# Small attention products of two heads issued in turns on the two halves of the array, and stick-breaking queries padded with zero rows

**Trace summary.** How to read it: one execution, slowest core, us unless ns; L and a number is a source line. 1 busy time by engine, 2 the same in 40 slices (tenths; PEclk the granted TensorE clock), 3 DMA queues, 4 the chain that set the end, 5 groups by cost and what they waited for, 6 DMA issues and landing times.

```text
span 2336.4 us, 43274 instructions
## 1 busy us (share of the span) xinstructions
PE 2263.3 (97%) x17490; PEld 2137.9 (92%) x17490; DVE 1513.9 (65%) x2590; ACT 1221.3 (52%) x2063; POOL 304.9 (13%) x285
## 2 busy tenths in 40 slices
PE   7999999899999999998999999999999999999998
PEld 7888888899988888898999999988999999988998
DVE  5764666788467546667984765666665665687664
ACT  4554445666445544556664544445544544565443
POOL 1000202200010002021001221000220121122221
PEclk9998999999999989999999999999999999999999
DMA  7332433455553325345555555433555555434554
GB/s 233 100 109 82 142 118 120 139 172 173 179 161 100 108 82 144 117 132 176 189 183 180 162 183 187 155 109 121 193 183 187 183 188 183 162 118 146 189 183 134
DMA packets 97815, 356.61 MB, mean 153 GB/s; under 512 B 10848, under 2 KB 12000, under 8 KB 97488
## 3 DMA queue, kind: packets, MB, share of 16 engines
q1 hardware_dynamic: 95328, 342.47, 45.5%
q0 software_dynamic: 2000, 10.38, 1.6%
q10 hardware_dynamic: 288, 0.99, 0.1%
HBM read 352.68 MB, written 1.12 MB: 151 GB/s over the span
## 4 chain that ended last, share of the span: by engine, by line
PE 87%; DVE 7%; ACT 3%; issue 1%; DMA 0%; POOL 0%; SPq 0%; DVEq 0%; ACTq 0%; POOLq 0%
PE pd L1184 26%; PE pd L1190 25%; PE pd L1187 25%; DVE wlo L2025 2%; PE pd L1322 2%; PE ps L1290 1%; DVE xl L2035 1%; PE pt L1301 1%; ACT whi L1593 1%; PE ps L1263 1%; PE ps L1278 1%; PE pd L1414 1%; PE pd L1409 1%; DVE h L2071 1%; DVE u L2064 1%
## 5 line engine op out<-in xcount | busy, mean ns | idle before, releaser
L1184 PE MATMUL pd<-xh,whi 128*128 128x256 f32 (+2 forms) x3584 | 1058.5, 295 | 21.5 <-issue 10.2
L1593 ACT ACTIVATE whi<-raw 128x1024 fp32r<-128x1024 f32 x650 | 685.1, 1055 | 719.6 <-PE pd L1190 705.1
L1187 PE MATMUL pd<-xl,whi 128*128 128x256 f32 (+2 forms) x3584 | 1027.9, 287 | 11.1 <-DVE xl L2035 10.4
L1190 PE MATMUL pd<-xh,wlo 128*128 128x256 f32 (+2 forms) x3584 | 1026.2, 286 | 1.0 <-DVE wlo L2025 1.0
L2025 DVE TENSOR_TENSOR wlo<-raw,whi 128x1024 fp32r<-128x1024 f32 x650 | 808.9, 1245 | 314.4 <-ACT whi L1593 312.6
L1184 PEld LDWEIGHTS pd<-xh,whi 128*128 128x128 f32 x3584 | 684.7, 191 | 60.0 <-issue 45.6
L1187 PEld LDWEIGHTS pd<-xl,whi 128*128 128x128 f32 x3584 | 684.0, 191 | 18.0 <-DVE xl L2035 14.9
L1190 PEld LDWEIGHTS pd<-xh,wlo 128*128 128x128 f32 x3584 | 685.4, 191 | 2.2 <-DVE wlo L2025 2.1
L1190 PE MATMUL pd<-ah,wlo 128*128 128x256 f32 (+1 forms) x1056 | 298.9, 283 | 0.0
L1187 PE MATMUL pd<-al,whi 128*128 128x256 f32 (+1 forms) x1056 | 297.8, 282 | 0.0
L1184 PE MATMUL pd<-ah,whi 128*128 128x256 f32 (+1 forms) x1056 | 297.5, 282 | 0.0
(11 more groups left out here) (317 smaller groups left out, 2597.8 us busy)
## 6 DMA issues: line engine op xcount, KB each, us to landing
raw<-in_w SPq DMA_DIRECT2D x648, 512.0 KB, 3.5
TA<-scr POOLq DMA_DIRECT2D x2, 1392.0 KB, 9.7
C<-in_c POOLq DMA_DIRECT2D x1, 2432.0 KB, 11.7
TD<-scr POOLq DMA_DIRECT2D x2, 1056.0 KB, 7.6
TD<-scr POOLq DMA_DIRECT2D x2, 768.0 KB, 12.4
h<-in_h SPq DMA_DIRECT2D x4, 272.0 KB, 7.3
out<-u SPq DMA_DIRECT2D x8, 128.0 KB, 1.8
C<-in_c POOLq DMA_DIRECT2D x1, 800.0 KB, 5.5
```

Source lines behind the costliest of these rows:

```text
L1184: e.matmul(out, hi, xh, start=begin, stop=False)
L1187: e.matmul(out, hi, xl, start=False, stop=False)
L1190: last = e.matmul(out, lo, xh, start=False, stop=end)
L1593: e.activation(m.whi[c % NSPL][:, 0:n], m.raw[c % NRAW][:, 0:n], ACT.Copy).then_inc(*self.up("ac_hi", ("hi", c)))
```

**Starting point.**

| what | value |
|---|---|
| time, median of 3 (lowest to highest) | 2339.37 us (2337.35 to 2343.75) |
| profiled execution: its own time, its span | 2338.26 us, 2336.4 us |
| mean granted TensorE clock of the profiled execution | 0.984 |
| PE / PEld / DVE / ACT / POOL busy, share of the span | 97% / 92% / 65% / 52% / 13% |
| chain that ended last: PE / DVE / ACT / issue | 87% / 7% / 3% / 1% |
| stick-breaking scores, 16 heads, L1473 and L1474 | 7.8 and 9.5 us busy |
| stick-breaking values, 16 heads, L1488 and L1489 | 7.8 and 4.6 us busy |
| dilated scores, 8 heads, L1474 and L1473 | 4.8 and 3.9 us busy |
| dilated values, 8 heads, L1489 | 3.1 us busy |
| retention scores, 8 heads, L1510 and L1511 | 5.6 and 3.0 us busy |
| retention values, 8 heads, L1489 | 1.6 us busy |
| fourth branch's values, 258 columns (the second layer) | 12.2 us busy |
| dense matmul to dense matmul, start to start, undisturbed | 0.118 us |

**Task.**

```python
# first block, fourth branch (twice: two layers), 8 query heads, T = 272, window 128
def _window_gqa(q, k, v, sink, bias):   # p = softmax(q k^T / 8 + bias, with a sink); o = p v
    ...
# second block, hybrid stage: 8 retention heads and 8 dilated heads, T = 256
scores = jnp.einsum('bhnid,bhnjd->bhnij', qc, kc) * decay_in
inner = jnp.einsum('bhnij,bhnje->bhnie', scores, vc)
...
s = jnp.einsum('...nqd,...nkd->...nqk', qb, kb) * (dh ** -0.5)
p = jnp.exp(s - m)
o = jnp.einsum('...nqk,...nkd->...nqd', p, vb) / den
# second block, stick-breaking stage: 16 heads, T = 256
z = jnp.einsum('bhqd,bhkd->bhqk', q_blk, kf) * (dh ** -0.5)
a = jnp.where(causal, jnp.exp(jax.nn.log_sigmoid(z) + later), 0.0)
return jnp.einsum('bhqk,bhkd->bhqd', a, vf)
```

**Modification.** Five things change. (1) The fourth branch's heads are planned in pairs (`attend_two`), and one step `weigh_two` issues both heads' value products, one matmul of one and one of the other in turns. (2) The dilated and retention scores of two heads are one step, `pair_scores`, in turns over the two halves of the rows. (3) All value products of the second block (`causal_weigh`) are one step for two heads, in turns over the two halves of the columns. (4) A stick-breaking head's queries lie in a tile of their own with the other 64 rows zero, and its score product uses all 128 rows; the zeros are written once by VectorE (`zero_queries`), and the copy of a query tile becomes two VectorE instructions of 64 rows. (5) The plan of the hybrid stage is moved, rings wb and wd grow from 3 to 4 and 5 buffers, odd dilated heads' turned weights are copied by VectorE and not ScalarE, and one copy takes out both dilated heads.

```diff
-        for h in range(8):
-            t = self.attend(("d", l, h), t) + 1.25
-            ends.append(t + 3.5)
+        for n in range(0, 8, 2):
+            t = self.attend_two(l, n, t) + 2.5
+            ends.append(t + 3.2)
...
+    def weigh_two(self, l, i):
+        ...
+        for j in range(3):
+            a = 3 * QT * j + TP - T1
+            for rows, key in zip(ROWS, keys):
+                last = e.matmul(out[rows, 0:n], m.DV[0:QT, j, rows], self.buf("PT", key)[0:QT, a:a + n],
+                                start=j == 0, stop=j == 2)
...
+    def pair_scores(self, kind, p):
+        ...
+        for part in range(2):
+            for rows, key in zip(ROWS, keys):
+                out, q, k = self.buf("s2", key), Q[rows, p, :], K[rows, p, :]
+                if kind == "ret":
+                    at, w, x = ((slice(0, 256), k[:, 0:128], q), (slice(256, 384), k[:, 128:256], q[:, 128:256]))[part]
+                else:
+                    at, w, x = ((slice(0, 128), q[:, 0:128], k[:, 0:128]), (slice(128, 384), q[:, 128:256], k))[part]
+                last = e.matmul(out[:, at], w, x, start=True, stop=True)
...
-    def causal_weigh(self, out, V, h, PT):
-        e, rows = self.e, slice(64 * (h % 2), 64 * (h % 2) + 64)
-        e.matmul(out[rows, 0:T2], V[:, 0, h * 64:h * 64 + 64], PT[:, 0:256], start=True, stop=False)
-        return e.matmul(out[rows, 128:256], V[:, 1, h * 64:h * 64 + 64], PT[:, 256:384], start=False, stop=True)
+    def causal_weigh(self, out, V, p, weights):
+        e = self.e
+        for j in range(2):
+            for r, rows in enumerate(ROWS):
+                c = slice((2 * p + r) * 64, (2 * p + r) * 64 + 64)
+                last = e.matmul(out[rows, 128 * j:256], V[:, j, c], weights[r][:, 256 * j:256 + 128 * j],
+                                start=j == 0, stop=j == 1)
+        return last
...
+    def stick_scores(self, h):
+        e, m, key = self.e, self.m, ("stick", h)
+        out, q, k = self.buf("s2", key), m.SQ[:, h, :], m.SK[:, h // 2, :]
...
+    def zero_queries(self, stage):
+        e, Q = self.e, self.m.SQ.rearrange("p (n r) t -> p n r t", r=2)
+        for s in self.ahead(("used", self.p.final[stage - 1, "down"])):
+            e.wait_ge(*s)
+        for r in range(2):
+            i = e.memset(Q[ROWS[1 - r], :, r, :], 0.0)
...
-         "tb": 6, "s2": 2, "o2": 1, "wb": 3, "wc": 3, "wd": 3, "su": 4}
+         "tb": 6, "s2": 2, "o2": 1, "wb": 4, "wc": 3, "wd": 5, "su": 4}
-        self.SQ, self.SK = sb("SQ", [128, 8, T2]), sb("SK", [128, 8, T2])
+        self.SQ, self.SK = sb("SQ", [128, 16, T2]), sb("SK", [128, 8, T2])
```

More of the change, by code:

```diff
@@ L311, in turn_weigh, with turn, attend_two @@
         kind, l, h = key
-        for i in range(2):
-            self.step("pe", t + 0.55 * i, "turn", key, i)
-            self.step("ac" if i == 0 else "dv", t + 0.55 * i + 0.2, "turned", key, i)
+        self.turn(key, t, 0.55)
         self.step("pe", t + 1.5, "weigh", kind, l, h)
         self.step("ac" if h % 2 else "dv", t + 2.1, "weighed", kind, l, h)
+    def turn(self, key, t, pace):
+        for i in range(2):
+            self.step("pe", t + pace * i, "turn", key, i)
+            self.step("ac" if i == 0 else "dv", t + pace * i + 0.2, "turned", key, i)
+    def attend_two(self, l, n, t):
+        one, two = ("d", l, n), ("d", l, n + 1)
+        t = self.fit(t, ("ps", one, 0, 1.2), ("ps", two, 1.25, 2.45), ("P", one, 0.4, 3.4), ("P", two, 1.65, 4.7),
+                     ("st", one, 0.4, 2.6), ("st", two, 1.65, 3.85), ("PT", one, 2.5, 5.1), ("PT", two, 3.6, 5.1),
+                     ("pt", ("turn", one, 0), 2.4, 2.9), ("pt", ("turn", one, 1), 2.95, 3.45),
+                     ("pt", ("turn", two, 0), 3.65, 4.15), ("pt", ("turn", two, 1), 4.2, 4.7),
+                     ("pd", ("o", "d", l, n // 2), 4.8, 5.8))
+        for i, key in enumerate((one, two)):
+            s = t + 1.25 * i
+            self.step("pe", s, "d_scores", l, n + i)
+            self.step("dv", s + 0.55, "d_max", l, n + i)
+            self.step("ac", s + 1.05, "d_exp", l, n + i)
+            self.step("dv", s + 1.7, "weights", "d", l, n + i)
+            self.turn(key, s + 2.4, 0.55)
+        self.step("pe", t + 4.8, "weigh_two", l, n // 2)
+        self.step("ac" if n % 4 else "dv", t + 5.35, "weighed", "d", l, n // 2)
+        return t
     def mixer(self, l, stage):
@@ L491, in mixer @@
         ends = []
-        for h in range(8):
-            t = self.attend(("d", l, h), t) + 1.25
-            ends.append(t + 3.5)
+        for n in range(0, 8, 2):
+            t = self.attend_two(l, n, t) + 2.5
+            ends.append(t + 3.2)
         for i in range(4):
-            s = max(ends[2 * i + 1], branch[2][7].end + 0.1 + 0.1 * i)
+            s = max(ends[i], branch[2][7].end + 0.1 + 0.1 * i)
             self.step("ac", s, "o_hi", "d", l, i)
@@ L645, in hybrid @@
         for p in range(4):
-            base = rv[p].end
+            base = s = rv[p].end + 0.7
+            self.hold("o2", s + 3.0, s + 3.5, ("dil", p))
+            self.step("pe", s, "pair_scores", "dil", p)
             for i in range(2):
                 h = 2 * p + i
[L649 to L664, removed]
@@ L665, in hybrid @@
-            self.step("ac", s + 2.9, "y_hi", stage, 4 + p, 1.0)
-            self.step("dv", s + 3.1, "y_lo", stage, 4 + p, 1.0)
+                key, e = ("dil", h), s + 0.4 * i
+                self.hold("s2", s, e + 0.6, key)
+                self.hold("wb", s + 0.2, e + 2.2, key)
+                self.hold("su", s + 0.2, e + 1.5, key)
+                self.hold("pt", e + 1.9 + 0.1 * i, e + 2.3 + 0.1 * i, key)
+                self.hold("wd", e + 2.1, s + 3.3, key)
+                self.step("dv", e + 0.35, "dil_max", h)
@@ new lines, in hybrid @@
+                self.step("ac", e + 0.6, "dil_exp", h)
+                self.step("dv", e + 1.15, "dil_weights", h)
+                self.step("pe", e + 1.9 + 0.1 * i, "dil_turn", h)
+                self.step(("ac", "dv")[i], e + 2.1 + 0.1 * i, "dil_turned", h)
+            self.step("pe", s + 3.0, "dil_weigh", p)
+            self.step("dv", s + 3.3, "dil_weighed", p)
+            self.step("ac", s + 3.55, "y_hi", stage, 4 + p, 1.0)
+            self.step("dv", s + 3.8, "y_lo", stage, 4 + p, 1.0)
@@ L667, in hybrid @@
+            s = base + 1.1
+            self.step("pe", s, "pair_scores", "ret", p)
             for i in range(2):
                 h = 2 * p + i
-                s = base + 1.4 + 0.6 * i
                 key = ("ret", h)
[L671 to L675, removed]
+                self.hold("s2", s, s + 0.6 + 0.25 * i, key)
+                self.hold("wd", s + 0.2, s + 1.7, key)
+                self.step("dv", s + 0.35 + 0.25 * i, "ret_decay", h)
@@ L676, in hybrid @@
+            s = base + 2.5
             self.hold("o2", s, s + 0.4, ("ret", p))
+            self.step("pe", s, "ret_weigh", p)
             self.step("pe", s, "ret_weigh", p)
@@ L707, in stick @@
         self.late.add(c0 + 2)
+        self.step("dv", c0 + 0.5, "zero_queries", stage)
         for p in range(8):
@@ L730, in stick @@
             self.keep("wd", key, w + 0.4)
[L731 to L735, removed]
             if h % 2:
+                self.keep("wd", ("stick", h - 1), w + 0.4)
+                self.hold("o2", w, w + 0.8, ("stick", h // 2))
+                self.step("pe", w, "stick_weigh", h // 2)
                 self.step("dv", w + 0.4, "stick_weighed", h // 2)
@@ L941, in __init__ @@
         for n in ("wb", "wc", "wd"):
-            self.ring[n] = [sb(f"{n}{i}", [128, 384]) for i in range(3)]
+            self.ring[n] = [sb(f"{n}{i}", [128, 384]) for i in range(RINGS[n])]
         self.yh, self.yl = sb("yh", [128, 8, T2], F32R), sb("yl", [128, 8, T2], F32R)
@@ L1042, in branch_d_done @@
 def branch_d_done(l):
-    return [("weigh", "d", l, 7), ("max", ("d", l, 7))]
+    return [("weigh", "d", l, 3), ("max", ("d", l, 7))]
 def values_place(m, src, l, t, i):
@@ L1071, in weighed_place @@
     if kind == "d":
-        rows = slice(64 * (h % 2), 64 * (h % 2) + 64)
-        return m.OF[rows, h // 2, at], src[rows, :][:, ::-1], [("o_lo", "c", l, h // 2)]
+        return m.OF[:, h, at], src[:, ::-1], [("o_lo", "c", l, h)]
     if kind == "a":
@@ L1087, in o_ready @@
         return [("head_mul", kind, l, h)]
-    return [("weighed", "c", l, h)] if kind == "c" else [("weighed", "d", l, 2 * h), ("weighed", "d", l, 2 * h + 1)]
+    return [("weighed", kind, l, h)]
 def o_scale(kind, l):
@@ L1110, in mixed_place @@
         return m.O[:, k, :], [("ret_gate", k)]
-    return m.O[:, k, :], [("dil_weighed", 2 * (k - 4)), ("dil_weighed", 2 * (k - 4) + 1)]
+    return m.O[:, k, :], [("dil_weighed", k - 4)]
 def x_unused(plan, stage):
@@ L1125, in conv_place @@
     return engine.buf("pd", t.key), ("dense", t.key)
-def stick_place(m, kind, q):
-    return (m.SQ[:, q, :], 0.125) if kind == "sq" else (m.SK[:, q, :], 1.0)
+ROWS = (slice(0, 64), slice(64, 128))
 class Tensor(Engine):
```

(105 more changed lines are left out.)

11 lines of the change are left out of this document (5 added, 6 removed).

**Predicted.** The prediction took TensorE, busy 97% of the span, as the bound. Its savings summed to 35 us, with memsets and extra copies cancelled against a vanishing 2.6 us wait, giving 2304 us, range 2293 to 2318 us.

**After the run.** New time over old: 0.9876, so faster.

The changed kernel takes 2312.72 us (median of 4, 2303.60 to 2314.84) against 2339.37 us (median of 4, 2337.35 to 2343.75): 26.65 us less, a ratio of 0.9876 with a 95% interval of 0.9846 to 0.9906. It is faster beyond noise.

A forecast was written before the change was run, and what follows sets the result against it.

The forecast's parts named there:

- the prediction's main step: Wherever two heads are issued together: two halves of the array work at once, so a pair costs what one head cost.
- A product on half of the array is slow by itself: Fourth branch's value products: a half-array pass keeps TensorE 0.265 us, twice the dense spacing of 0.118 us.
- The forecast of 0.4 us a head for the padded scores: Stick-breaking scores on all rows: two short passes fall from 0.33 to about 0.2 us; 0.4 us a head, 6 us for 16.
- Half of two heads' price, for scores and values: Paired steps cost half: fourth branch's values save 12.5 us, dilated values 4, dilated scores 4.3, retention scores 4.3 us.
- The fourth branch's values, 12.5 us: Fourth branch's value products in pairs: saves half of 12.7 us and of 12.2 us, so 12.5 us.
- the way to the other side: Pairs wait for the later head's weights, 1 to 2 us at 24 steps, halves overlap no better; near 2350 us; slower: 0.02.
- The hybrid stage, 12.6 us of scores and values (4 + 4.3 + 4.3): Hybrid stage: pairing saves 4 us on dilated values, 4.3 us on dilated scores and 4.3 us on retention scores.
- retention values: nothing: Retention heads' value products, already one step for two heads at 2.6 us: no saving.
- The wait ahead of the dilated values: Hybrid stage: a wait of 2.6 us on a copy may go, taken to cancel the memsets and extra copies.
- The stick-breaking stage, 6 us of scores and 4 us of values: Stick-breaking heads: scores save 0.4 us a head, 6 us for 16; values fall from 12.4 to 8.4 us, saving 4 us.
- Memsets and extra copies, 1 to 3 us if they hold up a split: Start of the stage: two memsets and eight more VectorE copies cost 1 to 3 us if they hold up a split.

**Why the prediction was right in direction and size, and where its steps missed.**

The prediction was 2304 us, 2293 to 2318 us; the changed kernel took 2312.72 us against 2339.37 us. The gain was forecast as 35 us and measured as 26.65 us.

**The main cause.** TensorE is the bound (97% busy), and a product on one half of the array keeps it for as long as two products on two halves. When two heads' products stand next to each other, the second is nearly free: in the second layer twelve passes of two heads took 1.53 us, six passes of one head 1.52 us. With only the fourth branch's two heads set apart by one or two dense blocks, the two layers' stretches grew by 13.06 us and the kernel took 2327.68 us beside 2336.59 us for the kernel before, more than half of the gain gone. This was the prediction's main step, and it held.

**"A product on half of the array is slow by itself."** This step was wrong, and the right numbers that came from it are luck. The prediction set the 0.265 us of a half-array pass against the 0.118 us of a dense matmul, and took 0.24 us for two passes of 256 columns on all rows. The trace before has the same fp32 passes on the whole array, and they are no faster:

```profile
L1448 PE MATMUL pd<-tb,C 128*128 128x256 f32 x32 | 9.8, 388 | 0.0
```

9.8 us for 32 passes is 0.31 us busy for each. Their second pass starts 0.22 us after the first; the 0.24 us was the start of the next dense matmul, which began 0.03 us behind the second pass and was itself followed only after 0.31 us:

```profile
1509.71 0.38 PE L1448 MATMUL pd<-tb,C 128*128 128x256 f32 x1
1509.74 0.47 PE L1184 MATMUL pd<-xh,whi 128*128 128x256 f32 x1
```

What one head on one half costs above its passes is an entry into the half shape and an exit from it, 0.34 us for the values and 0.39 us for the scores. The forecast of 0.4 us a head for the padded scores met this 0.39 us by chance.

**Half of two heads' price, for scores and values.** Held: a retention pair's scores went from 2 x 1.04 us to 1.05 us, the fourth branch's pair from 2 x 1.65 us to 1.66 us. The reason given, overlap of the halves, was two thirds of it in the score steps: with both heads' scores put on the same half a pair cost 1.70 us. So 0.65 us came from the overlap, and 0.38 us from entering and leaving the half shape once and not twice. The Trainium skill, in TensorEngine Tiling (Array Packing), "Key Properties", says that changing the tiling mode drains TensorE and that different tiles can load weights and multiply in parallel; this trace fits both sentences, with 0.38 us for an entry and exit and 0.65 us for the overlap.

**The fourth branch's values, 12.5 us.** The term was right for the products, and wrong for the time: the two stretches gained 2.64 and 5.38 us, 8.0 us. The prediction named waits of 1 to 2 us per pair as the way to the other side and then left them out of the sum. TensorE waited 4.0 us in the first layer and 1.3 us in the second (before 0.2 and 0.4 us) for a VectorE copy of the turned weights. In the plan a scaling and three maxima of the next pair (0.49 us each) stand ahead of this copy, and the pair's product comes 0.4 chunks behind it, where a head's product came 0.75 chunks behind it before. With these copies on ScalarE the two stretches fell by 5.12 us and the gain there is 13.1 us.

**The hybrid stage, 12.6 us of scores and values (4 + 4.3 + 4.3).** Measured 12.38 us, but by two omissions that offset each other. The prices gave what was forecast, 12.3 us. The step with the retention values stands twice in the changed plan, which the prediction passed over with "retention values: nothing"; it costs 2.6 us of TensorE, and with it issued once the stage is 2.00 us shorter. On the other side TensorE's waits in the stage fell from 5.8 to 3.3 us. The wait ahead of the dilated values, which the prediction set against the costs of zeroing and copying, fell from 2.6 to 0.4 us; but waits ahead of the retention variance grew from 1.2 to 2.5 us:

```profile
PE pd L1561 <- DVE RG L2633: 1.6, 1, 1.6
PE pd L1561 <- ACT sq L1989: 0.9, 3, 0.3
```

**The stick-breaking stage, 6 us of scores and 4 us of values.** Measured 6.95 us. The prices were right: a head's scores fell from 1.05 to 0.65 us with the zero rows, and 12 separate value steps at 0.99 us became 8. That is 6.3 us and 4.0 us. Of the 3.3 us that are missing 0.64 us is the zeroing (below). The rest are turns and scores beside them: TensorE reached the turns of the weights before VectorE's copies were done (waits of 2.4 us after, 1.0 us before), and three score steps right ahead of a turn gave nothing. With the product on half of the rows again the stage lost only 3.67 us. The prediction took the saved time of a queue as saved time of the end, which holds only where no later wait absorbs it.

**Memsets and extra copies, 1 to 3 us if they hold up a split.** They did hold one up, and it cost less, 0.64 us. The two memsets took 1.76 us each on VectorE, the split of a weight chunk came behind them, and a dense matmul waited for it; before the change there is no gap at this matmul:

```profile
1990.80 1.76 DVE L2211 MEMSET SQ<- 64x2048 f32 x1 [0.48 <-issue]
1993.03 1.76 DVE L2211 MEMSET SQ<- 64x2048 f32 x1 [0.47 <-issue]
1994.72 1.15 DVE L2058 TENSOR_TENSOR wlo<-raw,whi 128x1024 fp32r<-128x1024 f32 x1
...
1995.93 0.38 PE L1209 MATMUL pd<-xh,wlo 128*128 128x256 f32 x1 [0.38 <-DVE wlo L2058]
```

So of the 35 us forecast the stretches gave 27.35 us. The first two layers gave 4.5 us less than forecast, which the waits for copies (5.3 us) cover, the hybrid stage 0.2 us less, and the stick-breaking stage 3 us less. The last 1 us or so between 27.35 us and the measured difference lies in unchanged code; both profiled executions spent 71.7 us at the lower clock level, but elsewhere in the first two layers, and what that moves was not tested. The way to the other side was also added up wrong: 1 to 2 us at each of 24 steps and no gain from the halves would have been 2363 to 2387 us, and not 2350 us.

**What to carry to other kernels.**

A product that uses half of the array's rows or columns should stand next to one that uses the other half: then two cost what one costs. Compare such a product with products of the same type on the whole array, and not with the dense stream if that is of another type. Where no partner stands near, fill up the rows with zeros: that saves the entry and exit, 0.39 us here. A pair is still cheaper than two padded heads, 1.05 us against 1.31 us here, so pairing the stick-breaking scores as well might save another 2 us for 16 heads; this is an estimate from these prices, and nobody ran it. Put half-shaped work that must stay into one step to pay for one entry and exit. Then look at what the pair now waits for: the later head's last copy decides, and it must not stand behind the next pair's work in its engine's queue with little time left to the product.

**What the runs showed of the hardware.**

Turns are not needed for short steps. With all passes of the even head ahead of the odd head's, steps of two matmuls a head kept their time (the hybrid stage moved by 0.16 us, the stick-breaking stage by 0.00 us). Passes of the second head start ahead of passes of the first that stand before them in the program. The retention values of the kernel before show it by their sizes. It issues one head's matmul of 256 columns and its matmul of 128 columns, and then the other head's two, two passes each; all four passes of 256 columns start first:

```profile
1511.08 0.66 PE L1488 MATMUL ps<-wd,RV 128*64 128x256 f32 x4
1511.56 0.40 PE L1489 MATMUL ps<-wd,RV 128*64 128x128 f32 x4
```

With three matmuls a head the second train of passes began 0.49 us late and the pair took 1.94 us instead of 1.45 us. The Trainium skill, in TensorE: Matmul & The Clock Gate, "The mechanism", has a reorder window that lets a weight load pass matmuls in flight, and says that matmuls themselves start and end strictly in order; the starts recorded here differ from the second, so the measurement decides.

The same section of the Trainium skill says that a weight load overlaps matmuls in flight only where the row group differs, and names, a few lines above, the background weight buffer as another case. Value products here share their rows and differ in their columns, and they overlapped as well as the scores: twelve passes in 1.53 us, and the two heads' first weight loads and first passes all start within 0.01 us. Which of the two cases this is no run here shows.

Per pass, half of the array is as fast as the whole: an fp32 pass of 256 columns follows the last after 0.22 us and one of 128 columns after 0.11 us on either. What a half-shaped step costs on top, between dense blocks, is the same however many passes it has. For scores, on half of the rows, it is 0.39 us with four passes (price 1.04 us) and with eight on one half (1.70 us). For values, on half of the columns, it is 0.34 us with four passes on each half (0.99 us) and with eight (1.65 us).
